# Hybrid decoder layer: down projection by pairs of weight units and two token blocks per slot, and small carried operations on GpSimd

**Profile.** How to read it: one execution, slowest core, us unless ns; L and a number is a source line. 1 busy time by engine, 2 the same in 40 slices (tenths; PEclk the granted TensorE clock), 3 DMA queues, 4 the chain that set the end, 5 groups by cost and what they waited for, 6 DMA issues and landing times.

```text
span 851.2 us, 14891 instructions; the slowest of 8 cores (845.9 to 851.2 us)
## 1 busy us (share of the span) xinstructions
PE 767.3 (90%) x4716; PEld 366.8 (43%) x4716; DVE 478.2 (56%) x897; ACT 348.5 (41%) x642; POOL 166.0 (20%) x294
## 2 busy tenths in 40 slices
PE   1866399998989999999899999999889999999994
PEld 1433255554434544544335543444334444444441
DVE  2688852658458553568377553376656653632334
ACT  5386644472616341463445242355623332310102
POOL 3040511131244241113142030112030010100001
PEclk9995689999999999999999999999989999999997
DMA  8996233774878997398765684366833333855542
GB/s 238 301 223 136 59 105 39 146 142 72 204 127 163 184 190 144 79 255 214 178 120 154 156 194 129 105 190 195 178 87 103 109 106 118 242 148 149 152 115 99
DMA packets 61340, 128.62 MB, mean 151 GB/s; under 512 B 7648, under 2 KB 10880, under 8 KB 61104
## 3 DMA queue, kind: packets, MB, share of 16 engines
q1 hardware_dynamic: 46432, 101.84, 40.2%
q0 software_dynamic: 14832, 25.83, 21.4%
HBM read 127.48 MB, written 28.12 MB: 183 GB/s over the span
## 4 chain that ended last, share of the span: by engine, by line
PE 78%; DVE 10%; issue 4%; ACT 3%; DMA 2%; POOL 1%; SPq 1%; DVEq 0%; POOLq 0%; ACTq 0%
PE FB L565 32%; PE FB L591 16%; PE MB L424 8%; PE MB L534 6%; PE FB L424 3%; DMA RES<-w_in 2%; DVE TI L966 2%; DVE SM L988 1%; PE MB L504 1%; PE MB L602 1%; PE MB L416 1%; PE FB L583 1%; DVE TH L1041 1%; DVE RES L1050 1%; DVE XC L953 1%
## 5 line engine op out<-in xcount | busy, mean ns | idle before, releaser
L565 PE MATMUL FB<-XT,WF 128*128 128x512 bf16 x1408 | 321.4, 380 | 3.0 <-DVE RES L1050 3.0
L565 PEld LDWEIGHTS FB<-XT,WF 128*128 128x128 bf16 x1408 | 134.0, 98 | 162.3 <-issue 11.3
L591 PE MATMUL FB<-WF,FFT 128*128 128x512 bf16 x660 | 161.7, 389 | 10.8 <-DVE RES L1050 5.3
L808 ACT ACTIVATE TH<-FB 128x512 f32<-128x512 f32 x88 | 52.6, 597 | 201.9 <-PE FB L565 198.9
L1041 DVE SCALAR_TENSOR_TENSOR TH<-TH,FB 128x512 f32<-128x512 f32 x88 | 60.3, 686 | 107.3 <-PE FB L565 107.0
L1226 POOL DMA_DIRECT2D WF<-w_ffn x102 | 57.1, 564 | 271.3 <-PE MB L545 77.4
L591 PEld LDWEIGHTS FB<-WF,FFT 128*128 128x128 bf16 x660 | 61.0, 99 | 94.0 <-issue 35.9
L424 PE MATMUL MB<-XT,WIN 128*128 128x512 bf16 x328 | 79.0, 386 | 0.0
L1050 DVE TENSOR_TENSOR RES<-FB,RES 128x512 f32<-128x512 f32 x64 | 40.0, 684 | 66.0 <-PE FB L591 62.6
L1172 POOL TENSOR_SCALAR SM<-SM 128x1 f32<-128x1 f32 (+1 forms) x68 | 16.6, 244 | 290.5 <-ACT JUNK L710 250.7
L1043 DVE SCALAR_TENSOR_TENSOR FFT<-FB,TH 128x512 bf16<-128x512 f32 x88 | 60.9, 692 | 9.4
(11 more groups left out here) (240 smaller groups left out, 876.9 us busy)
## 6 DMA issues: line engine op xcount, KB each, us to landing
WF<-wf_scr SPq DMA_DIRECT2D x162, 256.0 KB, 2.7
WF<-w_ffn POOLq DMA_DIRECT2D x94, 256.0 KB, 6.5
wf_scr<-WF SPq DMA_DIRECT2D x64, 256.0 KB, 6.8
RES<-xp SPq DMA_DIRECT2D x16, 512.0 KB, 8.3
y_p<-RES SPq DMA_DIRECT2D x16, 512.0 KB, 4.8
RES<-w_in SPq DMA_DIRECT2D x14, 512.0 KB, 7.6
XSTG<-xp SPq DMA_DIRECT2D x9, 512.0 KB, 8.1
RES<-w_out SPq DMA_DIRECT2D x8, 512.0 KB, 6.0
```

The costliest lines, as they stand in the source:

```text
L565: ins = e.matmul(FB[ib][:, :], w, XT2[:, c, :], start=(c == 0), stop=(c == 7))
L591: ins = e.matmul(FB[s][:, :], FFT[:, fl * 512 + s * 128:fl * 512 + (s + 1) * 128], WF[:, p % NW, q2 * 512:(q2 + 1) * 512], start=(fl == 0) ...
L808: e.activation(TH[:, f % 2, :], FB[2 * fl % 4][:, :], AF.Tanh, scale=0.5).then_inc(*done("th", t, f))
```

**Old kernel.**

- Time, median of 3 runs: 854.36 us (853.25 to 854.39)
- The profiled execution's own time: 852.7 us
- Span of its slowest core (first to last instruction): 851.2 us (cores 845.9 to 851.2)
- TensorE busy, of the span: 767.3 us, 90%
- VectorE / ScalarE / GpSimd busy: 478.2 / 348.5 / 166.0 us
- Mean granted TensorE clock: 0.961 of 2.4 GHz
- DMA: 128.62 MB, mean 151 GB/s

**Computes.**

```python
xn = _rmsnorm(x, norm1_g)
z = jnp.einsum('btd,de->bte', xn, w_in)
xr, gr, q, k, v = jnp.split(z, IN_SPLITS, axis=-1)
xc, new_conv = _causal_conv(xr, conv_buf, conv_w, conv_b)
hs, h_last = _rglru(xc, h0, gate_a_w, gate_a_b, gate_x_w, gate_x_b, lru_lambda)
rec = hs * jax.nn.gelu(gr)
att = _prompt_attention(q, k, v, attn_sinks)
mix = jnp.concatenate([_rmsnorm(rec, rec_norm_g), _rmsnorm(att, attn_norm_g)], axis=-1)
h = x + jnp.einsum('bte,ed->btd', mix, w_out)
hn = _rmsnorm(h, norm2_g)
ff = jax.nn.silu(jnp.einsum('btd,df->btf', hn, w_gate)) * jnp.einsum('btd,df->btf', hn, w_up)
y = h + jnp.einsum('btf,fd->btd', ff, w_down)
```

**Change tried.**

- **Down projection.** Slots of a dh go in pairs. Both units of a pair must have landed at its first slot; a slot then takes two token blocks over both units (four FFT blocks; three in the last pair), so 8, 8, 8, 8, 6, 6 matmuls where there were 8, 8, 8, 8, 8, 4. `blocks(dh, pc)` says which: 2, 3 and then 0, 1; for the last pair of dh = 1 first 0, 1. Both units of a pair are released after its second slot. The last loop (L583) stays.
- **Additions.** `adds` for two blocks stand in the slot of the last unit, for the other two in the slot after.
- **GpSimd** gets the two HALO copies (`halo_in`, `halo`), the HCAR copy and the sink's sum `sd`. ScalarE's copy into XR now waits for the scan instead of the HCAR copy, and its exponential of the sink for the `den0` of two tasks before.

```diff
 def timetable(t):
-    if t >= 0:
-        for h in range(2):
-            for dh in range(2):
-                for s in range(4 if t < NT and not (h and dh) else 0):
-                    task(34 * h + 28 + 6 * dh, 1, "adds", t, h, dh, s)
     if t >= 1:
         for s in range(4):
-            task(2 * s if t == NT else 0, 1, "adds", t - 1, 1, 1, s)
+            if t == NT or s >= 2:
+                task(2 * s if t == NT else 0, 1, "adds", t - 1, 1, 1, s)
             task(2 * s + 1 if t == NT else 1 + s, 5, "norm", "f", t - 1, s)
+    for h in range(2 if 0 <= t < NT else 0):
+        for s in (2, 3, 0, 1):
+            task(34 * h + (27 if s >= 2 else 28), 1, "adds", t, h, 0, s)
+        for s in range(4 if not h else 2 if t < NT - 1 else 0):
+            task(34 * h + (33 if s < 2 else 34), 1, "adds", t, h, 1, s)
...
+    def blocks(dh, pc):
+        first = (0, 1) if dh and pc >= 4 else (2, 3)
+        return tuple((s + 2 * (pc % 2)) % 4 for s in first)
...
     def unit_used(n):
-        return ("acc", t, h, dh, 3) if pc == 5 and t != RT else ("piece", n)
+        return ("acc", t, h, dh, blocks(dh, 5)[1]) if pc >= 4 and t != RT else ("piece", n + 1 - pc % 2)
...
     def used_slot(n):
-        if fl is None or t != RT:
-            return n
-        return t * UNITS + 34 * h + min(4 * (fl // 2) + 3, 22)
+        if fl is None:
+            return n + 1 - pc % 2
+        return n if t != RT else t * UNITS + 34 * h + min(4 * (fl // 2) + 3, 22)
...
         def ffn(j, t):
...
-            for s in ((2, 3, 0, 1) if d == 0 else (0, 1, 2, 3)):
-                if pc == 0:
+            pair = p - pc % 2
+            pe.wait_ge(*after(*unit_landed(pair + 1)))
+            for s in blocks(dh, pc):
+                if pc < 2:
                     pe.wait_ge(*(after("add", t, h, 0, s) if dh else after("ffm", t, HF * h + (9 if s >= 2 else 10))))
-                for q2, fl in enumerate(fls):
+                for fl in range(pc // 2 * 4, min(pc // 2 * 4 + 4, HF)):
                     pe.wait_ge(*after("ffm", t, HF * h + fl))
-                    ins = e.matmul(FB[s][:, :], FFT[:, fl * 512 + s * 128:fl * 512 + (s + 1) * 128], WF[:, p % NW, q2 * 512:(q2 + 1) * 512], start=(fl == 0), stop=(fl == HF - 1))
-                if pc == 5:
+                    w = WF[:, (pair + fl % 4 // 2) % NW, fl % 2 * 512:(fl % 2 + 1) * 512]
+                    ins = e.matmul(FB[s][:, :], FFT[:, fl * 512 + s * 128:fl * 512 + (s + 1) * 128], w, start=(fl == 0), stop=(fl == HF - 1))
+                if pc >= 4:
                     ins.then_inc(*done("acc", t, h, dh, s))
-            if pc < 5 and t != RT:
+            if pc in (1, 3) and t != RT:
                 ins.then_inc(*done("piece", p))
...
         def rg(k, u, a):
...
-                    act.wait_ge(*after("hcar", *((u, c - 2) if c >= 2 else (u - 1, c + 2))))
+                    act.wait_ge(*after("hs", *((u, c - 2) if c >= 2 else (u - 1, c + 2))))
...
                 act.wait_ge(*after("sd", u, m))
+                if m >= 2 or u:
+                    act.wait_ge(*after("den0", *((u, m - 2) if m >= 2 else (u - 1, m + 6))))
...
         def rg(k, u, a):
+            if k in (2, 3):
+                c = a + k - 2
+                xr = XR[c % 2]
+                pool.wait_ge(*(after("halo", u - 1, c) if u else after("init")))
+                if u or c >= 2:
+                    pool.wait_ge(*after("hs", *((u, c - 2) if c >= 2 else (u - 1, c + 2))))
+                e.tensor_copy(xr[:, 0:3], HALO[:, c, :]).then_inc(*done("halo_in", u, c))
+                pool.wait_ge(*after("xr", u, c))
+                pool.wait_ge(*after("halo_in", u, c))
+                e.tensor_copy(HALO[:, c, :], xr[:, 512:515]).then_inc(*done("halo", u, c))
...
                 pool.wait_ge(*after("hs", u, c))
+                e.tensor_copy(HCAR[:, c:c + 1], TI[c % 2][:, 511:512]).then_inc(*done("hcar", u, c))
                 pool.wait_ge(*after("gx", u, c))
...
+        def att(k, u, m):
+            if k == 2:
+                o, cp = 44 + 4 * (m % 2), m % 2
+                pool.wait_ge(*after("nm", u, m))
+                e.tensor_tensor(SM[:, o + 24:o + 28], SM[:, o:o + 4], COLS[:, 48 + 4 * cp:52 + 4 * cp], ALU.add).then_inc(*done("sd", u, m))
```

More of the change, by code:

```diff
@@ L33 @@
     "pool_prep": ("init", "kvinit"),
-    "dve_conv": ("halo_in", "conv", "halo"),
-    "dve_attn": ("nm0", "nm", "sd", "den0", "den"),
+    "pool_halo": ("halo_in", "halo"),
+    "dve_attn": ("nm0", "nm", "den0", "den"),
     "pool_root": ("rv", "rs", "av", "ap", "gv", "gr", "gs"),
@@ L602, in ffn @@
                     ins = e.matmul(ps[0:NSMP, :], FFTS[:, HF * h + fl, :], WF[:, p % NW, q2 * 512:(q2 + 1) * 512], start=(fl == 0), stop=(fl == HF - 1))
-                ins.then_inc(*done("piece", p))
+                if pc % 2:
+                    ins.then_inc(*done("piece", p))
         def smp(_, k):
@@ L937, in rg @@
                 cw = lambda j: COLS[:, 4 * c + j:4 * c + j + 1]
-                if u == 0:
-                    dve.wait_ge(*after("init"))
-                elif c < 2:
-                    dve.wait_ge(*after("halo", u - 1, c))
-                dve.wait_ge(*latest("hs"))
-                e.tensor_copy(xr[:, 0:3], HALO[:, c, :]).then_inc(*done("halo_in", u, c))
                 dve.wait_ge(*after("xr", u, c))
@@ L953, in rg @@
                     e.scalar_tensor_tensor(xc[:, :], xr[:, j:j + 512], cw(j), xc[:, :], ALU.mult, ALU.add).then_inc(*done("conv", u, c, j))
-                e.tensor_copy(HALO[:, c, :], xr[:, 512:515]).then_inc(*done("halo", u, c))
             if k in (7, 9):
@@ L963, in rg @@
                 dve.wait_ge(*after("aa", u, c))
-                if u:
-                    dve.wait_ge(*after("hcar", u - 1, c))
+                dve.wait_ge(*(after("hcar", u - 1, c) if u else after("init")))
                 e.tensor_tensor_scan(ti[:, :], XR[c % 2][:, 0:512], ti[:, :], HCAR[:, c:c + 1], ALU.mult, ALU.add).then_inc(*done("hs", u, c))
-                dve.wait_ge(*after("hs", u, c))
-                e.tensor_copy(HCAR[:, c:c + 1], ti[:, 511:512]).then_inc(*done("hcar", u, c))
         def rstat(k, u):
@@ L990, in att @@
                 e.tensor_tensor(nm, nm, NSINK[:, 4 * cp:4 * cp + 4], ALU.min).then_inc(*done("nm", u, m))
-            if k == 2:
-                dve.wait_ge(*after("nm", u, m))
-                e.tensor_tensor(SM[:, o + 24:o + 28], nm, COLS[:, 48 + 4 * cp:52 + 4 * cp], ALU.add).then_inc(*done("sd", u, m))
             if k == 4:
@@ L1050, in adds @@
             e.tensor_tensor(x, FB[s][:, :], x, ALU.add).then_inc(*done("add", t, h, dh, s))
-            if t == RT and s == 3:
+            if t == RT and s == (3 if dh else 1):
                 x = XSMP[:, dh * 512:(dh + 1) * 512]
@@ L1247, in pool_program @@
         pool.wait_ge(*after("pw", 1))
-        walk(e, {"norm": norm, "rg": rg, "rstat": rstat, "tail": tail, "smp": smp, "lead": lead, "ffn": ffn})
+        walk(e, {"norm": norm, "rg": rg, "rstat": rstat, "att": att, "tail": tail, "smp": smp, "lead": lead, "ffn": ffn})
     def sp_program(e):
```

**Effect.** The kernel now needs 2.2% less time.

The changed kernel takes 834.52 us in the median (834.24 to 835.63) against 853.81 (852.12 to 854.39) for the kernel before on the same chip: a ratio of 0.978, 95% interval 0.9762 to 0.9797. The profiled execution took 834.31 us, the span of its slowest core 832.8 (cores 829.4 to 832.8), 18.4 less than before. The forecast was 838.0, range 832 to 848, faster with a chance of 0.92.

The account below looks back on a forecast made before the run. TensorE was taken to bound the kernel. Down projection 17.7 plus prologue 2.0, less 1.0 for the copy, 1.5 contention and 1.0 swallowed, gave 16.2 us: 838 us in the median, range 832 to 848.

Parts of the forecast that it names:

- Bound, and the price of a gap: TensorE sets the time; each gap costs its idle time plus 0.16 us drain, and 0.5 us pace mid-half.
- middle: Passage from output half dh=0 to dh=1 in a down projection; gain 4.5 us besides block 2's first half.
- Entry, exit: Start of a half's down projection, gain 5.4 us; return from it to gate/up, gain 3.8 us.
- Long middle: Block 2, first half, dh=0 to dh=1: TensorE's 3.56 us wait becomes 1.8, clock stays up; gain 4.0 us.
- Swallowed wins, -1.0: 1.0 us taken off the gain for wins in blocks 0 to 2 that stalls for exponentials absorb.
- The first rival: Wins in blocks 0 to 2 come back as waits for ScalarE's exponentials or VectorE: 844.5 us, chance 0.18.
- Pairs' weights at nothing: Both units of a pair must land a slot earlier; at least 3.7 us is left, so no cost.
- Prologue, -2.0: Before 136 us, moving small operations off VectorE, where they stand in the line, changes the time by -2.0 us.
- The copy behind REC, +1.0: Block 2: copy into the convolution's next input waits behind GpSimd's product REC; 1.0 us lost with the next chunk.
- contention, +1.5: A tenth of 80 moved operations at 0.2 us each on the path takes 1.5 us off the gain.
- GpSimd's price of such an operation: Each moved operation takes 0.2 us at least, about 1.0 with VectorE in its way; GpSimd 16 to 20 us busier.
- the second rival: 80 moved operations lock VectorE for 16 us, half of it on the path, 6.5 us more: 844.5 us, chance 0.12.

Follow-up runs that it names:

- the pairs alone: Kernel before with the paired down projection and split additions only, copies and sink sums left on VectorE; 838.49 us, ratio 0.9831.
- the slots moved there: Kernel before with two attention task starts moved (last block's mixing 27 to 26, block 0's 26 to 27); 848.71 us, ratio 0.9937.
- additions late: Changed kernel with all four additions in the slot after, matmul order by pairs kept; 837.55 us, ratio 0.9813.
- copies alone: Kernel before with only the HALO and HCAR copies moved to GpSimd, sink sums left on VectorE; 850.43 us, ratio 0.9967.

**Why the prediction was right, and where not.**

- **Bound, and the price of a gap**: held. Where no attention work runs, idle time + 0.16 of drain, + 0.5 of pace in a middle, less what was left at an entry, gave by stage: block 0 second half 1.62 forecast, 1.61 measured; block 1 second half 1.08, 1.18; block 2 second half 2.15, 2.14; block 3 2.28, 2.28, and its end 0.85, 0.89.
- **Entry, exit**: held; no wait for the last FFT block or at an exit is left. Block 1's first half gave 2.87 of 3.22.
- **Long middle**: the steps held. The wait was forecast at 1.8 and is 1.60, the clock stayed up, ScalarE was late next (0.51). The stage gave 4.6 of 5.2.
- **Swallowed wins, -1.0**: this term failed, in size and in what it was for. It was 2.2 (17.7 less 15.5), and 2.9 in the kernel with the pairs alone (14.8). In block 0's first down projection the exit's wait did go, and the stall grew by only 0.53 us. What the sum left out is the clock behind the stall: 2.9 us on a core where it falls, and it fell on all eight, for one of eight before. So the stage with the part ahead of it gained nothing, where 1.35 was forecast; where the clock stayed up (pairs only, core 0) the forecast held. The trace before showed it on its own core, eight matmuls in 3.51 us, and I had not priced it. The first rival, wins that come back as waits, is the 0.53 of this place; its full size (6.5 us) was wrong.
- **Pairs' weights at nothing**: held; no core of the changed kernel waits for a weight, and on most there is more in hand than read.
- **Prologue, -2.0**: measured 2.1, but for another reason than argued. I named the sink's sums (0.77 in the line) and the normalisation of 1.74; the sums give 0.15, and bringing the slow normalisation back costs nothing. The copies gave it.
- **The copy behind REC, +1.0, and contention, +1.5**: the net of both failed. The convolution in block 2 does wait 1.78 us for the copy, and taking it ahead of REC gains 1.95 us in two stages; but against the kernel before nothing is lost in these stages (67.82 for 67.86, 66.01 for 66.18), and the stall stayed at 1.80 for 1.83, where I had said it would grow by 0.6. Doubling the operations costs about 1 us where GpSimd is 10.5 us busier, so a tenth on the path is near for operations that are added. For operations that are moved, VectorE has the same work less, and no loss is left in these stages of the changed kernel; that the one pays for the other is my reading, no run separates it.
- **GpSimd's price of such an operation**: the groups show 331 to 372 ns on average, not 0.2 us, hence 29 us more and not 16 to 20. It is 0.19 alone and up to 1.1 beside long operations of VectorE, and GpSimd had the time. One of my signs of being wrong showed all the same: ScalarE stood for the sink's sum three times, 2.3 us in all (1.0 at most).
- **The lock**: the second rival's mechanism is there and its price is not. An operation of VectorE of one form stands until GpSimd's product ends (L994 with 1.15 us above, L911 with 1.69), while the reductions from PSUM that run beside a product keep their 0.66 to 0.68 (12 of them in the changed kernel's trace). The Trainium skill says this (SBUF — State Buffer, "SBUF: two separate sides": an exclusive lock, of VectorE operations with two SBUF inputs or in a two-port mode against GpSimd's; who starts first has it for the whole instruction). The traces agree. But a small operation takes 0.2 us, and VectorE's busy time is 466.1 us with 80 or with 160 of them; what grows is GpSimd's own time for them, 0.33 to 0.37 us on average.

In sum: 16.2 forecast; swallowed wins and the clock behind the stall cost 1.2 more than allowed, contention and the copy 2.3 less (0.2 for 2.5), the prologue gave 0.1 more: 17.4, and 0.8 of loads' arrival, which is none of the change: 18.2 on the mean of the cores. Two sizes were off in opposite directions, so that the forecast of 838 is as near as it is (834.5) by some luck: with the clock's loss alone it would have been about 839, with the small operations' terms alone about 836.

**What to carry to other kernels.**

Price a gap as its idle time plus the drain and the pace behind it, and the sum holds to a tenth wherever nothing else waits close behind. Where another engine's chain ends a long wait a few microseconds later, what is won ahead of it goes into that wait, and with it goes the clock on more cores: price both, or move that chain too (two numbers of the timetable were worth 5 us here, a quarter of the whole change). Read such a place on all cores, since the slowest one may not be typical. If two consumers share banks in turn, let the producer finish them in two groups one slot apart: the order alone is most of the gain, the early addition matters only beside other work. Small operations may go to an engine that idles, but look at what each then stands behind.

**What was not expected of the hardware.**

TensorE's clock after a wait, by the granted clock of all eight cores: behind 1.60 us (changed kernel, block 2) it stayed up on all. Behind 2.15 us it fell on none in the kernel before and on six with the slots moved there; behind 2.31 on four; behind 2.92 on one; behind 3.3 on three (additions late); behind 3.45 on all eight in the changed kernel and on six with the pairs alone; behind 3.56 on all eight. A wait of 1.54 us close behind one of 1.12 took it down on six of eight cores, and 1.80 behind 1.12 at the same place (copies alone) on none. So the length of the wait does not decide it: cores of one execution with the same wait at the same place differ, and one core's trace does not tell what a wait costs. And since the cores of one execution differ by 3 to 5 us mostly through the arrival of the loads, the mean over the cores of one profiled run resolves 0.1 us in a later stage whose clock is the same on all of them, where medians of whole runs resolve one.
